# A two-block network on one core: a new order of work in its second tile, with other PSUM banks and weight buffers

## The edit

Of the second tile: gram0, tok3, gram1, nt and the first powers of the scan stand among attention's projections; the value projections become a generator of their own, worked between the powers, scores and exponentials; the transposes by token are made one at a time between the powers. For this GRAM_BANK moves to banks 2 and 3 and the transposes to banks 1, 3 and 4. Scores and softmax go by halves of the heads. The first norm of tile 1 takes its sum of squares on ScalarE while VectorE applies the gain and takes the second sum; the normed tile is written and turned in two halves. Of the ten places, one arena place is loaded when the gathers are done, one after attention and one after the scan's products, where before one was loaded after the scan's products, one after the first chunk of the output projection and one after its last. Padding products ahead of the output projection go; the table of the last square root is loaded ahead of its use.

```diff
-GRAM_BANK = (4, 0)
+GRAM_BANK = (2, 0)
+TOK_BANK = {3: 4, 0: 1, 1: 3, 2: 4}
...
 ORDER = """sum norm gain norm1 xn turn xres more rw0.0 rw0.1 rw1.0 rw1.1 mixl rw2.0 rw2.1 loin rw3.0 lora rw3.1 sigw mixk scan rw4.0 rw4.1 ksum kn
-rw5.0 rw5.1 exps mixr kmod rw6.0 rw6.1 rkk rw7.0 bonus rw7.1 mixv gup kk mb0.0 mb0.1 tilde mb1.0 mb1.1 bon mb2.0 mb2.1 aff mb3.0 mb3.1 msq
-mb4.0 mb4.1 msum rms mb5.0 qk mb5.1 tok mscore0 gram0 mscore1 gram1 nt soft pow1 exp pow2 prob0 prob1 mturn0 pow3 mturn1 pow4 att pow5
-om0 z1 om1 wu fg0 fg1 fg2 fg3 phi0 om2 st0 phi1 st1 om3 st2 q2 yp st3 ys ln1 ln2 ln3 or0 or1 or2 or3 tn0 norm2 tn1 route""".split()
+rw5.0 rw5.1 exps mixr kmod rw6.0 rw6.1 rkk rw7.0 bonus rw7.1 mixv gup kk mb0.0 mb0.1 tilde mb1.0 mb1.1 bon gram0 tok3 aff mb2.0 mb2.1 gram1 nt
+mb3.0 mb3.1 msq pow1 tok0 msum rms pow2 tok1 mb4.0 qk pow3 tok2 mscore0 soft0 mb4.1 mscore1 exp0 pow4 soft1 mb5.0 pow5 exp1
+mb5.1 prob0 z1 mturn0 prob1 wu mturn1 fg0 fg1 fg2 fg3 att phi0 st0 phi1 om0 st1 om1 st2 q2 yp om2 st3 ys ln2 om3 ln3
+or0 or1 or2 or3 tn0 tn1 norm2 route""".split()
...
+        xg, xsc = xn3[1], area(12288, D)
...
-        sc = [area(7168, NH, P), area(17536, NH, T)]
+        sc = [[area(7168 + 512 * i, 4, P) for i in range(2)], tiles(17536, 16256, 4, T)]
...
-        in_ring = {at: slots_of(2 * i) for i, at in enumerate((0, 1, 2, 3, 6, 7))}
-        in_arena = {4: 2048, 5: 16384, 8: 12288}
+        in_ring = {at: slots_of(2 * i) for i, at in enumerate((1, 2, 3, 4, 7, 8))}
+        in_arena = {0: 20160, 5: 16064, 6: 2048}
...
             for m in range(PLACES):
                 if m in in_ring:
                     sp.wait_ge(chunk_done, max(n for n in range(C_MOE) if slot_of(n) in in_ring[m]) + 1)
-                elif m == 4:
+                elif m == 0:
+                    sp.wait_ge(v_done, PICKS)
+                    sp.wait_ge(*pair_in(0))
+                elif m == 5:
                     sp.wait_ge(pv_mm, TT)
+                elif m == 6:
                     sp.wait_ge(yp_mm, TT)
                     sp.wait_ge(fg_mm, 4 * TT)
-                elif m == 5:
-                    sp.wait_ge(chunk_done, AT["o2", 0, TT - 1] + 1)
-                elif m == GATES_MATS:
+                else:
                     sp.wait_ge(gmoe_moved, 1)
                     sp.wait_ge(router_mm, TT + 1)
-                else:
-                    sp.wait_ge(chunk_done, AT["o2", N_O2 - 1, TT - 1] + 1)
                 pair(m // E_PAIRS, m % E_PAIRS, m)
...
+                for j in range(nk):
+                    yield "exp%d" % j
+                    act.wait_ge(mexp_in, tt + j + 1)
+                    for par in range(2):
+                        for c in range(4 // nk * j, 4 // nk * (j + 1)):
+                            h, one = 4 * par + c, sc[tt][par][:, c, :]
+                            act.activation(one, one, ACT.Exp, scale=float(HD) ** -0.5,
+                                           bias=mx[:, 0, h:h + 1], accum_out=mx[:, 1, h:h + 1]).then_inc(mexp_out, 1)
...
+            def values(tt):
+
+                yield "mb5.1"
+                act.wait_ge(chunk_done, AT["mb", MB_ORDER[5], tt] + 1)
+                act.wait_ge(mb_out, 3 * tt + 2)
+                act.copy(mv[:, tt, :], psum[:, V_BANK[tt], :]).then_inc(mb_out, 1)
...
                 yield "norm"
-                deviation(tt)
+                if tt:
+                    norms[0] += 1
+                    act.wait_ge(ms_ready, norms[0])
+                    act.activation(psum[:, 4:6, :].rearrange("p a c -> p (a c)"), xres[:, tt, :], ACT.Square,
+                                   scale=float(D) ** -0.5, accum_out=stat[:, tt:tt + 1]).then_inc(sq_summed, 1)
+                    act.wait_ge(sq_summed, 1)
+                    act.activation(stat[:, 2 + tt:3 + tt], stat[:, tt:tt + 1], ACT.Sqrt,
+                                   bias=stat[:, 6:7]).then_inc(std_ready, 1)
+                else:
...
-                yield "tok"
-                for i in range(0, 4, 2):
-                    act.wait_ge(tok_mm, 4 * tt + i + 1)
-                    dst = tok[tt][:, i, :].rearrange("p (h c) -> p h c", h=NH) if i else az[tt][:, :, 0, :]
-                    act.copy(dst, psum[:, i, :].rearrange("p (h c) -> p h c", h=NH)).then_inc(tok_ready, 1)
                 for lv in range(1, 5):
                     yield "pow%d" % lv
                     dst = (nts, pw_t)[lv % 2][tt]
                     act.wait_ge(pt_mm, 4 * tt + lv)
                     act.copy(dst, psum[:, 2, 0:T].rearrange("p (h t) -> p h t", h=NH)).then_inc(pt_out, 1)
+                    if lv in (1, 3):
+                        i = lv - 1
+                        yield "tok%d" % i
+                        act.wait_ge(tok_mm, 4 * tt + i + 2)
+                        dst = tok[tt][:, i, :].rearrange("p (h c) -> p h c", h=NH) if i else az[tt][:, :, 0, :]
+                        act.copy(dst, psum[:, TOK_BANK[i], :].rearrange("p (h c) -> p h c", h=NH)).then_inc(tok_ready, 1)
                 yield "ys"
...
+                act.preload_act_table_set("sqrt_and_others")
...
+                yield "norm2"
+                deviation(tt)
...
-                yield "soft"
-                dve.wait_ge(sc_read, 2 * tt + 1)
-                ordered(dve.tensor_reduce(mx[:, 0, :], sc[tt], AX_X, ALU.max))
-                dve.tensor_scalar(mx[:, 0, :], mx[:, 0, :], -float(HD) ** -0.5, None, ALU.mult).then_inc(mexp_in, 1)
+                    yield "soft%d" % j
+                    dve.wait_ge(sc_read, tt + j + 1)
+                    for par in range(2):
+                        hs = slice(4 * par + heads * j, 4 * par + heads * (j + 1))
+                        ordered(dve.tensor_reduce(mx[:, 0, hs], sc[tt][par][:, heads * j:heads * (j + 1), :], AX_X, ALU.max))
+                        ins = dve.tensor_scalar(mx[:, 0, hs], mx[:, 0, hs], -float(HD) ** -0.5, None, ALU.mult)
+                    ins.then_inc(mexp_in, 1)
...
-                dve.tensor_scalar(xn3[tt], x, one(12), None, ALU.mult).then_inc(xn_ready[2], 1)
-                yield "xres"
-                ordered(scaled(tt, x, x))
+                if tt:
+                    norms[0] += 1
+                    last.then_inc(ms_ready, 1)
+                    dve.wait_ge(vec_step, steps[0])
+                    dve.wait_ge(ms_ready, norms[0])
+                    dve.wait_ge(loaded_rows, 32)
+                    yield "gain"
+                    ordered(dve.tensor_tensor(xg, x, gfin, ALU.mult))
+                    yield "norm1"
+                    ordered(dve.tensor_tensor_reduce(xsc, xg, xg, 1.0 / D, 0.0, ALU.mult, ALU.add, one(8)))
+                    dve.wait_ge(std_ready, norms[0])
+                    norms[0] += 1
+                    ordered(dve.reciprocal(one(4), one(2)))
+                    dve.scalar_tensor_tensor(one(0), one(8), one(4), one(4), ALU.mult, ALU.mult).then_inc(ms_ready, 1)
+                    yield "xn"
+                    dve.wait_ge(std_ready, norms[0])
+                    ordered(dve.reciprocal(one(12), one(14)))
+                    ordered(dve.tensor_tensor(one(12), one(12), one(4), ALU.mult))
+                    for h in range(2):
+                        hs = slice(512 * h, 512 * h + 512)
+                        dve.tensor_scalar(xsc[:, hs], xg[:, hs], one(12), None, ALU.mult).then_inc(xn_ready[2], 1)
+                    yield "xres"
+                    ordered(scaled(tt, x, xg))
...
+                yield "gram0"
+                grams(0)
+                yield "tok3"
+                dve.wait_ge(tok_mm, 4 * tt + 1)
+                v_in = psum[:, TOK_BANK[3], :].rearrange("p (h c) -> p h c", h=NH)
+                ordered(dve.tensor_reduce(v_mean[:], v_in, AX_X, ALU.add))
+                dve.scalar_tensor_tensor(tok[tt][:, 3, :].rearrange("p (h c) -> p h c", h=NH),
+                                         v_mean[:].unsqueeze(2).to_broadcast([P, NH, HD]), -1.0 / HD, v_in,
+                                         ALU.mult, ALU.add).then_inc(tok_ready, 1)
                 yield "aff"
 
                 dve.wait_ge(tilde, tt + 1)
@@ -1568,22 +1641,8 @@
...
-                for p, i in enumerate(MB_ORDER):
+                for p, i in enumerate(MB_ORDER[0:4]):
                     n = AT["mb", i, tt]
...
+                pe.wait_ge(mb_out, 3 * tt + 3)
...
+            def values(tt):
+
+                for p in range(4, 6):
+                    n = AT["mb", MB_ORDER[p], tt]
+                    half = psum[:, V_BANK[tt], (p % 2) * CW:(p % 2 + 1) * CW]
+                    for c in range(2):
+                        yield "mb%d.%d" % (p, c)
+                        if c == 0:
+                            chunk(n)
+                        if p == 4 and c == 0:
+                            pe.wait_ge(mb_out, 3 * tt + 1)
+                        for k in range(4 * c, 4 * c + 4):
+                            last = pe.matmul(half, hT3[tt][:, k, :], wide(n)[:, k, :], start=(k == 0), stop=(k == KD - 1),
```

(96 more changed lines are left out.)

118 lines of the change are left out of this document (45 added, 73 removed).

## What the kernel has to compute

```python
def second_block(x, ...):                       # x: (256, 1024)
    h = rms_norm(x, norm1_g) * (1 + scale1) + shift1
    proj = h @ w_in                             # 1824 columns for the scan, 1536 for attention
    y_rwkv = rwkv7_time_mix(proj[..., :1824])   # 8 heads of 64, state carried over the tokens
    y_moba = moba_attention(proj[..., 1824:])   # 8 heads of 64; 256 tokens are one causal block
    x = x + gate1 * (concat([y_rwkv, y_moba]) @ w_out)
    h = rms_norm(x, norm2_g) * (1 + scale2) + shift2
    return x + gate2 * moe_ffn(h)               # 32 experts, top 4, 12.6 MB of weights each
```

## Where the time went without the edit

| what | value |
|---|---|
| median of 3 runs | 1960.34 us (1957.57 to 1961.04) |
| profiled execution: own time, span | 1958.51 us, 1956.7 us |
| PE, DVE, ACT, POOL busy | 1734.8, 918.3, 468.3, 287.2 us |
| mean DMA rate over the span | 395 GB/s |
| first half of the experts' loop on the chain | PE psum L2391 19%, L2422 10%, L2434 3% |
| DMA on the chain | 23% of the span |

### One profiled run, no edit

The page is one execution under the profiler, slowest core; times in us unless marked ns, Lnnn a source line. Parts: engine busy times, 40 slices in busy tenths (PEclk is TensorE's granted clock), DMA queues, the critical chain, the costliest instruction groups (busy, mean ns, idle before and its releaser), DMA issues.

```text
span 1956.7 us, 29699 instructions
## 1 busy us (share of the span) xinstructions
PE 1734.8 (89%) x12014; PEld 814.4 (42%) x12014; DVE 918.3 (47%) x1988; ACT 468.3 (24%) x1188; POOL 287.2 (15%) x286
## 2 busy tenths in 40 slices
PE   9999988666679887878889999999999999999997
PEld 7888554211136533316773333333333333333332
DVE  4755877788564856654433232323232323222222
ACT  1011444433345533433211110111011011101100
POOL 1001443333433344430000000000000000000000
PEclk9999998766679889968989999999999999999999
DMA  9993999999999999999429999999999999999997
GB/s 394 377 403 122 421 420 422 420 421 421 422 419 420 418 416 419 417 409 370 175 100 428 427 426 427 427 428 428 427 428 428 428 428 427 428 428 427 428 428 299
DMA packets 81850, 772.98 MB, mean 395 GB/s; under 512 B 9076, under 2 KB 9332, under 8 KB 10200
## 3 DMA queue, kind: packets, MB, share of 16 engines
q1 hardware_dynamic: 44192, 500.50, 60.9%
q0 software_dynamic: 36864, 268.45, 33.1%
q10 hardware_dynamic: 696, 2.66, 0.4%
HBM read 770.53 MB, written 1.05 MB: 394 GB/s over the span
## 4 chain that ended last, share of the span: by engine, by line
PE 61%; DMA 23%; DVE 9%; issue 4%; ACT 3%; POOL 0%; SPq 0%; DVEq 0%; ACTq 0%
PE psum L2391 19%; DMA ring<-in_expert_uv,arena 13%; PE psum L2422 10%; PE psum L1973 6%; PE psum L1816 6%; DMA arena<-in_expert_uv,arena 3%; PE psum L2434 3%; PE psum L1930 2%; DMA gates_mats<-in_w_gate_up 2%; DMA ring<-in_w_gate_up 2%; DMA arena<-in_w_gate_up 2%; PE psum L2089 2%; DVE ring L1363 2%; PE psum L2015 2%; PE psum L1908 1%
## 5 line engine op out<-in xcount | busy, mean ns | idle before, releaser
L1973 PE MATMUL psum<-ring,arena 64*64 64x512 f32 x1584 | 273.1, 775 | 107.2 <-ACT arena L899 105.4
L1363 DVE CUSTOM_DVE_ANT_0 ring<-ring,arena 128x1024 f32<-128x1024 f32 x198 | 241.8, 1225 | 129.5 <-DMA ring<-in_expert_uv,arena 120.8
L2391 PE MATMUL psum<-ring,arena 128*64 128x512 f32 x1248 | 274.9, 594 | 3.9 <-DMA ring<-in_w_gate_up 3.1
L763 POOL DMA_INDIRECT ring<-in_expert_uv,arena x198 | 212.9, 1075 | 321.0 <-PE psum L1973 294.8
L1755 DVE TENSOR_SCALAR arena<-psum 128x512 f32<-128x512 f32 x32 | 22.1, 692 | 373.8 <-PE psum L2391 373.8
L1073 ACT ACTIVATE arena<-arena 128x512 f32<-128x512 f32 x32 | 20.2, 630 | 732.1 <-DVE arena L1755 732.1
L2391 PEld LDWEIGHTS psum<-ring,arena 128*64 128x64 f32 x1248 | 87.6, 137 | 186.8 <-issue 177.3
L1973 PEld LDWEIGHTS psum<-ring,arena 64*64 64x64 f32 x1584 | 52.5, 157 | 269.7 <-ACT arena L899 248.5
L2422 PE MATMUL psum<-ring,arena 128*64 128x512 f32 x608 | 134.7, 595 | 0.6
L2391 PE MATMUL psum<-arena 128*64 128x512 f32 x592 | 132.1, 594 | 0.9 <-DMA arena<-in_w_gate_up 0.9
L890 ACT ACTIVATE late<-late 128x1 f32<-128x1 f32 x256 | 51.6, 201 | 295.8 <-DVE late L1363 291.8
(11 more groups left out here) (363 smaller groups left out, 2058.6 us busy)
## 6 DMA issues: line engine op xcount, KB each, us to landing
ring<-in_w_gate_up SPq DMA_DIRECT2D x78, 2048.0 KB, 28.9
ring<-in_stream SPq DMA_DIRECT2D x91, 1024.0 KB, 12.2
ring<-in_w_down SPq DMA_DIRECT2D x38, 2048.0 KB, 29.0
arena<-in_w_gate_up SPq DMA_DIRECT2D x37, 2048.0 KB, 28.3
arena<-in_w_down SPq DMA_DIRECT2D x20, 2048.0 KB, 27.6
gates_mats<-in_w_gate_up SPq DMA_DIRECT2D x13, 2048.0 KB
gates_mats<-in_w_down SPq DMA_DIRECT2D x6, 2048.0 KB
ring<-in_expert_uv,arena POOLq DMA_INDIRECT x198
```

Of the source, the lines that this page charges most:

```text
L763: pool.indirect_dma_start(rows_of[b].rearrange("p u d -> p (u d)"), None, expert_uv, bass.IndirectOffsetOnAxis(peer_i[:, tt, k:k + 1], 0)) ...
L1363: dve.tensor_tensor_reduce(u, u, h2[tt], 1.0, 0.0, ALU.mult, ALU.add, peer_h[:, tt, k:k + 1]).then_inc(dot_done, 1)
L1973: last = pe.matmul(psum[o:o + 64, 6 * tt + h, :], diag[rows, c % 4, :], rows_of[b][rows, 1, h * 512:(h + 1) * 512], start=(k == 0), stop=( ...
L2391: last = pe.matmul(psum[CAP * h:CAP * h + CAP, gu, :], x, w[:, at:at + 512], start=False, stop=(kt == GU_CHUNKS - 1), skip_group_check=True)
```

## Timing with the edit

Run time went down by 1.1%.

The changed kernel took 1938.45 us (median of 5 runs, 1936.92 to 1940.42), against 1960.34 us before: a ratio of 0.9891 with a 95% interval of 0.9881 to 0.9902, so 21.4 us less (19.2 to 23.3). The forecast was 10.7 us less, half of that, and the measured time lies just under the low end of its range, 1939 us.

A forecast was written before the change was run, and what follows sets the result against it. The prediction took the experts' loop as transfer-bound, with only its start to gain: 7 us of filled idle time, 1.5 us of clock and 2.2 us from the first norm, 10.7 us in sum, gave 1949.6 us, range 1939 to 1959 us.

The forecast's parts named there:

- the interleaving: Second tile, 960 to 990 us: value projections and attention's stages fill about 60% of 11.7 us idle, 7 us; kept clock, 1.5 us.
- the first norm: Second tile's first norm: one VectorE pass of 1.22 us dropped, half-tile writing and turning perhaps 1 us more; 2.2 us.
- The loop is bound by transfers, and only its start counts: Experts' loop: near its end each pair waits for weights, 58.8 us apart; what counts is how much earlier the first expert starts.
- Loading some of the ten weight places earlier: Ahead of the experts: places are full, or nearly, when the first expert begins; earlier loads only move DMA idle time; given nothing.
- The rival: Second tile: TensorE's fixed order holds up the scan, later stages lose their filling; about 1964 us; slower had a chance of 0.11.

## Review

### Why the prediction was wrong

The direction and the mechanism were right: the kernel is faster because the second tile ends earlier and the loop over the experts starts as much earlier. In the profiles the first expert product moved from 1040.68 to 1022.57 us, 18.1 us, and the loop took 916.02 us before and 916.03 after. The size was wrong by a factor of two: 10.7 us were forecast, and 21.4 us were measured.

Main cause. The order of the second tile's stages carries most of the 21.4 us. With the old serial order and all else as changed the kernel took 1953.39 us, 14.1 us more than the changed kernel by its ratio. In its profile the stretch from the first attention projection to the output projection, which the order governs, took 83.53 us with 15.1 us of idle time, against 75.13 us with 8.9 us idle in the changed kernel; the rest of the difference stands in other stretches, for the most part at a lower clock, and that the order puts it there is not shown. With only the four value-projection pieces of 1.9 us moved out from between the scan's powers (a chain of small products, each of which waits for VectorE and ScalarE to pass on the one before) it took 1949.03 us, 10.0 us more, and the same stretch 82.44 us. So the filling of the pauses between the powers is the larger part of it. The first norm comes next: put back alone, it gave 1943.77 us, 5.3 us more. Each of these three differences is uncertain by 3 to 4 us, an estimate from the intervals of the ratios. Weight places, and the small pieces of gate and tail together, each cost 1.4 us when put back, within the uncertainty. Parts put back singly need not add to the whole.

The step that failed. The forecast was the sum of two terms, the interleaving (8.5 us) and the first norm (2.2 us); every other stretch ahead of the loop was put at nothing, without a reason. In the profiles of the two kernels these two terms came out at 8.03 and 3.05 us, close to the forecast. Another 7.0 us came from stretches that had no term: the scan's projections, 2.98 us; the tail, from the output projection to the first expert, 2.79 us; and the end of the gathers, 1.26 us. The remaining 3.3 us, between the 18.1 us of the profiles and the 21.4 us of the medians, stand in no profile of these two kernels. The profiled execution after is the slowest of its five, and in four other kernels with the same order the stretch that it governs was shorter still, so part of the 3.3 us is probably there.

Point by point:

- The loop is bound by transfers, and only its start counts: right. The waits for weights near the end recur every 58.8 us for two experts in both profiles.
- Loading some of the ten weight places earlier moves idle time of the DMA and gives nothing: nearly right in size, and wrong as a rule. It was read from the old kernel, whose tail of 22.3 us was just long enough to fill the ten places: the last was requested at 1030.24 us, the DMA ran without a pause from there past the first release at 1044.37 us (busy share 1.01 from 1030 to 1050 us), and the loop lost nothing. The changed kernel with the old places has the same loads at the same distance from the output projection, but a tail of 19.5 us, and its experts took 918.71 us instead of about 916.0: 2.7 us lost to late transfers. The time rose by 1.4 us, not resolved.
- The interleaving fills 60% of 11.7 us idle, 7 us, and gives 1.5 us of clock: right in its mechanism, and about right in the profile of the changed kernel, partly by luck. The idle time was taken from three slices of 10 us, but the stretch from the first attention projection to the output projection had 15.2 us of it (83.16 us long, 68.00 busy). The changed kernel's profile has this stretch at 75.13 us, 8.03 us less: idle time fell by 6.2 us, busy time by 1.8 us. In four kernels that keep the order and have something else put back (the weight places, the first norm, the small pieces of gate and tail, the padding alone) it took 69.72 to 72.33 us, 10.8 to 13.4 us less: there idle time fell by 7.8 to 9.7 us, and at clocks of 0.95 to 1.00 instead of 0.90 the same work kept TensorE busy for 1.6 to 4.7 us less. So both terms tend to be too small, and a single profile of this stretch can be off by 5 us.
- The first norm gives 2.2 us: its stretch is 3.05 us shorter. The sum left out what stands behind it, the scan's projections. Their first 32 products took 5.75 us before and 3.93 us after; TensorE had idled 4.3 us around the turn of the tile before (2.71 and 1.58 us) and 0.8 us after. With the old norm put back they took 6.31 us, but with the new one they took up to 6.27 us in other kernels, so how much of this the norm brings stays open.
- The other 1.2 us of the scan's projections are the gate's up-projection: the change also takes its eight products in two groups, four of 128 rows and then four of 32, where they alternated before. The lines of the diff printed above leave this out.
- The tail went from 22.32 to 19.53 us. In the old kernel TensorE's clock was 0.50 from 1030.36 to 1036.36 us; in the changed one it was 1.00 in the whole tail. The removed padding products alone are not the reason: with only them put back the kernel took 1938.13 us, with a tail of 19.52 us. Whether the old order of the last norm is, or chance, stays open.
- The rival, that TensorE's fixed order holds up the scan, came true only in a small part. Up to the products that follow the powers (996.35 us before, 972.63 us after) idle time in the interleaved stretch fell from 12.0 to 3.5 us; behind them it rose from 3.1 to 5.4 us.

The Trainium skill, page "TensorE: Matmul & The Clock Gate", section "Part 1: The HAM clock gate (the "warmup" mystery)", says that the engine's clock has a low and a full level, set by how busy it has been, and that the same kernel can lose a different number of matmuls to it from run to run. The traces agree: the same 32 products behind the first norm took 3.93, 4.72, 5.56 and 6.27 us in profiles of kernels that share this norm.

### What to carry to other kernels

Where a chain of small products passes between engines, put independent products of about the length of each pause between its steps; do not work them off ahead, since moving four pieces of 1.9 us cost 10 us here. Count idle time over the whole stretch that an order governs, not in the slices where it is most visible. Give every stretch between the change and the loop a term, if only for its clock: two that had none gave 5.8 us here. Do not take the worth of an order from one profile, since five profiles with the same order had the same stretch between 69.7 and 75.1 us. When the stage just ahead of a transfer-bound loop gets shorter, look again at whether the prefetch still finishes in time: buffers that came free late cost 2.7 us once the tail was 2.8 us shorter.

### What the runs showed of the hardware

- Five padding products (ten records) took 4.56 to 6.34 us in the profiles of the kernels with the new norm, at a granted clock of 1.00 down to 0.71. Where they took 4.56 us, TensorE then idled 2.3 us and the 32 projection products took 4.72 and 6.27 us; where they took 6.34 us it idled 0.5 us, and the 32 products took 3.93 us at a clock of 1.00 (2.4 GHz). The slower padding left less idle time. Two kernels lie between, with 5.55 us of padding, 1.3 us idle, and 5.55 us for the products. It is not a rule that shows in every profile: a fifth kernel, with 5.62 us of padding and 1.2 us idle, had 3.93 us too.
- Eight products that alternate between 128 and 32 rows of weights took 3.29 us, the same in two groups 2.14 us, both at full clock: 0.19 us for each of the six changes saved (1.15 / 6). The start flags of the products changed with the grouping and were not tried apart. The Trainium skill, page "TensorEngine Tiling (Array Packing)", section "Key Properties", says that a change of the tiling mode drains the engine; the 0.41 us from one of these products to the next, against 0.27 us in a group, fits it.
- A table load on ScalarE took 1.28 us, in the old kernel and in the changed one, and in the changed kernel's norm the next ACTIVATE stood right behind it (890.67 + 1.28 us, then 891.96 us). The Trainium skill, page "ScalarE: Activation LUTs", section "What ACT_TABLE_LOAD costs", adds a drain of about 1.38 us to a load of 1.283 us; here the load agrees and no drain shows.
